# Neighbourhood attention by pairs of heads and grid rows: row-tiled scores, column-tiled values, weights scaled before their transposes, bias tables laid out by the host

### What does this kernel compute?

```python
def one_row(args):
    r, q_row = args
    r0 = jnp.clip(r - kh // 2, 0, rows - kh)
    k_band = lax.dynamic_slice_in_dim(kg, r0, kh, axis=1)
    v_band = lax.dynamic_slice_in_dim(vg, r0, kh, axis=1)
    ...
    bias = jnp.where(col_ok[None, :, None, :], bias, -jnp.inf)
    s_loc = jnp.einsum('bqhd,brkhd->bhqrk', q_row, k_band).astype(jnp.float32) + bias
    s_ctx = jnp.einsum('bqhd,bchd->bhqc', q_row, k_ctx).astype(jnp.float32)
    s = jnp.concatenate([s_loc.reshape(bsz, heads, GRID_W, n_loc), s_ctx], -1)
    p = jax.nn.softmax(s, axis=-1).astype(v.dtype)
```

### What was edited?

The unit becomes a group `d` of two grid rows of one head pair (8 groups), and the 128 queries of a matmul are 2 rows of one head where they were 1 row of two heads. `scores` is done in two halves of 512 keys; in each, head 0 uses rows 0 to 63 of the array and head 1 rows 64 to 127, each into a bank of its own. The exponentials, the division by the sum (now on the weights, by GpSimd, L788 of the changed kernel) and the transposes of group `d` come one group later than its scores. `values` has its operands swapped: head 0 writes output partitions 0 to 63 and head 1 64 to 127, 64 columns of the array each, and the result is already turned. The host lays out the whole bias per core and group (128 x 2 x 768 values), SyncE loads it into `bm` (one buffer), and GpSimd's tables and masks go. The zeros that are stored to `u_dram` now come from `prt`. Core of the diff:

```diff
+        UNITS = NB * OROWS // 2
+        QP = 2 * GW
...
-        held = []
         for p in range(NB):
             for kind in ("k", "v", "q"):
-                piece(kind, p, between=held)
-                held = []
+                piece(kind, p)
+                if kind == "k" and p:
+                    ORDER.append(("output", 2 * p - 2))
             ORDER.append(("turn values", p))
-            for i in range(OROWS):
-                u = OROWS * p + i
-                ORDER.append(("scores", u))
-                if u:
-                    ORDER.append(("turn output", u - 1))
-                piece(*rest.pop(0), between=[("turn weights", u)])
-                if i == OROWS - 1 and p + 1 < NB:
-                    held = [("values", u)]
-                elif u == 0:
-                    ORDER.append(("values", u))
-                else:
-                    piece(*rest.pop(0), between=[("values", u)])
-        ORDER.append(("turn output", UNITS - 1))
+            for r in range(2):
+                d = 2 * p + r
+                ORDER.append(("scores", (d, 0)))
+                piece(*rest.pop(0))
+                if r and d > 1:
+                    ORDER.append(("output", d - 2))
+                ORDER.append(("scores", (d, 1)))
+                if d:
+                    ORDER.append(("turn weights", (d - 1, 0)))
+                ORDER.append(("exp", (d, 0)))
+                piece(*rest.pop(0))
+                if d:
+                    ORDER.append(("turn weights", (d - 1, 1)))
+                ORDER += [("exp", (d, 1)), ("bias", d + 1), ("scale", (d, 0))]
+                piece(*rest.pop(0))
+                ORDER.append(("scale", (d, 1)))
+                if d:
+                    ORDER.append(("values", d - 1))
+        piece(*rest.pop(0))
+        ORDER += [("output", UNITS - 2), ("turn weights", (UNITS - 1, 0))]
+        piece(*rest.pop(0))
+        ORDER.append(("turn weights", (UNITS - 1, 1)))
+        piece(*rest.pop(0))
+        ORDER.append(("values", UNITS - 1))
+        piece(*rest.pop(0))
+        ORDER.append(("output", UNITS - 1))
...
-            qbd = sb(cx, "qbd", [P, 2, OROWS, P])
...
+            qs = sb(cx, "qs", [P, 2, OWN])
             bm = sb(cx, "bm", [P, 2, NEAR])
-            ss = sb(cx, "ss", [P, NEAR])
+            ss = sb(cx, "ss", [P, 2, NEAR])
...
+
+                    def bias(d):
+                        after(sp_, psc_read, 2 * d)
+                        sp_.dma_start(bm[:, :, LC:], a["bias"][d]).then_inc(bm_in, 16)
+                    bias(0)
...
+                        if what == "bias" and n < UNITS:
+                            bias(n)
...
-                    def bias(u):
-
-                        after(pool, nm_done, u - 1)
-                        first = NKH - 1 - OROWS - u % OROWS
-                        g.tensor_tensor(bm[:, u % 2, LC:].rearrange("p (a b) -> p a b", b=GW), bt[:, first:first + KROWS, :],
-                                        rowm[:, u % OROWS, :].unsqueeze(2).to_broadcast([P, KROWS, GW]), ALU.add).then_inc(bm_done, 1)
...
-                        g.memset(qbd[:, :, :, :], 0.0).then_inc(zeroed, 1)
+                        g.memset(prt[:, :, :], 0.0).then_inc(zeroed, 1)
...
                                 zeros()
-                                table(0)
-                            if n == 4:
-                                pool.wait_ge(vec_land, 80)
-                                pool.wait_ge(zeros_out, 32)
-                                masks(0)
-                                bias(0)
-                        if what == "scores" and n + 1 < UNITS:
-                            if (n + 1) % OROWS == 0:
-                                masks((n + 1) // OROWS)
-                            bias(n + 1)
-                            if (n + 2) % OROWS == 0 and n + 2 < UNITS:
-                                table((n + 2) // OROWS)
+                        if what == "scale":
+                            d, h = n
+                            q = row_stat[:, d % 2, h, :]
+                            pool.wait_ge(inv_done, 2 * d + h + 1)
+                            g.tensor_scalar(pr[:, h, :], pr[:, h, :], q[:, 4:5], None, ALU.mult).then_inc(scaled, 1)
...
-                            p, i = divmod(n, OROWS)
+                            d, c = n
+                            p, r = divmod(d, 2)
                             pe.wait_ge(near_read, max(all_read("q", p), all_read("k", p)))
-                            after(pe, nm_done, n)
-                            for c in range(2):
-                                mm = pe.matmul(psc[:, c, :], qbd[:, p % 2, i, :], kt[:, p % 2, c * CH:(c + 1) * CH], start=True, stop=True)
+                            after(pe, psc_read, 2 * d + c)
+                            for h in range(2):
+                                x = slice(DH * h, DH * h + DH)
+                                mm = pe.matmul(psc[:, h, :], qs[x, p % 2, r * QP:(r + 1) * QP], kt[x, p % 2, c * CH:(c + 1) * CH], start=True, stop=True)
                             mm.then_inc(s_mm, 1)
                         elif what == "turn weights":
-                            pe.wait_ge(exp_done, n + 1)
-                            after(pe, pt_read, 2 * n)
-                            pe.wait_ge(vk_read, 2 * (n // OROWS + 1))
+                            d, h = n
+                            pe.wait_ge(scaled, 2 * d + h + 1)
+                            after(pe, pt_read, 2 * turned)
+                            pe.wait_ge(vk_read, 2 * values_turned)
                             for c in range(NEAR // P):
-                                mm = pe.transpose(ppt[:, c // 4, (c % 4) * P:(c % 4 + 1) * P], pr[:, n % 2, c * P:(c + 1) * P], ident[:, :])
+                                mm = pe.transpose(ppt[:, c // 4, (c % 4) * P:(c % 4 + 1) * P], pr[:, h, c * P:(c + 1) * P], ident[:, :])
                             mm.then_inc(p_mm, 1)
+                            turned += 1
                         elif what == "values":
-                            pe.wait_ge(pt_read, 2 * (n + 1))
-                            after(pe, on_done, n)
+                            d = n
+                            pe.wait_ge(pt_read, 4 * (d + 1))
+                            after(pe, yb_done, d - 1)
                             for c in range(NEAR // P):
-                                mm = pe.matmul(po[:, 0:P], prt[:, n % 2, c * P:(c + 1) * P], vk[:, n // OROWS % 2, c, :],
-                                               start=(c == 0), stop=(c == NEAR // P - 1))
+                                for h in range(2):
+                                    x = slice(DH * h, DH * h + DH)
+                                    mm = pe.matmul(po[x, d % 2 * QP:(d % 2 + 1) * QP], vk[:, d // 2 % 2, c, x], prt[:, h, c * P:(c + 1) * P],
+                                                   start=(c == 0), stop=(c == NEAR // P - 1))
                             mm.then_inc(pv_mm, 1)
-                        elif what == "turn output":
-                            pe.wait_ge(on_done, n + 1)
-                            after(pe, yb_done, n)
-                            pe.transpose(po[:, P:2 * P], on[:, n % 2, :], ident[:, :]).then_inc(ot_mm, 1)
...
+                                after(act, s_mm, 4 * (t - 1))
+                                ins = s_.mul(qs[:, t % 2, :], src, DH ** -0.5)
...
+                        elif what == "exp":
+                            d, h = n
+                            act.wait_ge(nm_done, 2 * d + h + 1)
+                            after(act, p_mm, 2 * (d - 1) + h + 1)
+                            q = row_stat[:, d % 2, h, :]
+                            s_.activation(pr[:, h, :], ss[:, h, :], ACT.Exp, bias=q[:, 2:3], accum_out=q[:, 3:4]).then_inc(exp_done, 1)
...
+                            d, c = n
+                            dve.wait_ge(s_mm, 2 * d + c + 1)
+                            if c == 0:
+                                dve.wait_ge(bm_in, 16 * d + 16)
+                                dve.wait_ge(zeroed, 3)
+                                after(dve, exp_done, 2 * d)
                             dve.nop(nofuse=True)
-                            st(v.tensor_tensor_reduce(ss[:, :], psc[:, :, :].rearrange("p a b -> p (a b)"), bm[:, n % 2, :], 1.0,
-                                                   -3e38, ALU.add, ALU.max, q[:, 0:1]))
-                            v.tensor_scalar(q[:, 1:2], q[:, 0:1], -1.0, None, ALU.mult).then_inc(nm_done, 1)
+                            x = slice(c * CH, (c + 1) * CH)
+                            for h in range(2):
+                                ins = v.tensor_tensor_reduce(ss[:, h, x], psc[:, h, :], bm[:, h, x], 1.0, -3e38, ALU.add, ALU.max,
+                                                             row_stat[:, d % 2, h, c:c + 1])
+                                dve_steps.add(ins) if h == 0 else ins.then_inc(psc_read, 1)
+                            if c == 1:
```

(35 more changed lines are left out.)

92 lines of the change are left out of this document (29 added, 63 removed).

### Where does the old version spend its time?

One profiled execution on the slowest core, in us unless ns is written; L12 is line 12 of the kernel. 1 busy time (PEld: TensorE's weight loads), 2 busy tenths in 40 slices (PEclk: granted clock), 3 DMA queues, 4 the chain that ended last, 5 costly groups with the idle time before them and its releaser, 6 DMA issues. The chain is left out here.

```text
span 1089.8 us, 16381 instructions; the slowest of 8 cores (1072.6 to 1089.8 us)
## 1 busy us (share of the span) xinstructions
PE 941.0 (86%) x5986; PEld 822.5 (75%) x5986; DVE 657.0 (60%) x1137; ACT 526.0 (48%) x1017; POOL 450.7 (41%) x337
## 2 busy tenths in 40 slices
PE   4668889789989999979997989989989769996796
PEld 1228778678878878979897888879968757775784
DVE  4746862783742642354554682764946847988586
ACT  5546646443555645343445736637446243222451
POOL 0435312231231232253453562743825224776582
PEclk9759899999999999989999998989989879999898
DMA  9937543443453534469644242233320255540481
GB/s 267 338 138 231 171 140 126 144 130 103 143 171 128 166 109 134 136 204 309 209 138 126 70 127 68 96 100 117 88 69 20 107 188 181 186 155 1 122 270 39
DMA packets 88030, 157.05 MB, mean 144 GB/s; under 512 B 9864, under 2 KB 53706, under 8 KB 86797
## 3 DMA queue, kind: packets, MB, share of 16 engines
q1 hardware_dynamic: 85902, 148.27, 43.0%
q0 software_dynamic: 2048, 7.73, 1.9%
HBM read 123.47 MB, written 32.51 MB: 143 GB/s over the span
## 5 line engine op out<-in xcount | busy, mean ns | idle before, releaser
L184 PE MATMUL pb<-uh,wh 128*128 128x260 f32 x768 | 229.2, 298 | 5.7 <-POOL ul L1328 4.5
L186 PE MATMUL pb<-uh,wl 128*128 128x260 f32 x768 | 222.7, 290 | 0.0
L185 PE MATMUL pb<-ul,wh 128*128 128x260 f32 x768 | 222.5, 290 | 0.0
L184 PE MATMUL pp<-uh,wh 128*128 128x256 f32 (+2 forms) x544 | 177.7, 327 | 18.9 <-DVE wl L967 9.0
L782 POOL TENSOR_TENSOR wl<-wide,wh 128x1024 fp32r<-128x1024 f32 x28 | 68.4, 2442 | 262.7 <-ACT wh L877 262.7
L185 PE MATMUL pp<-ul,wh 128*128 128x256 f32 (+2 forms) x544 | 172.1, 316 | 0.0
L186 PE MATMUL pp<-uh,wl 128*128 128x256 f32 (+2 forms) x544 | 172.0, 316 | 0.0
L184 PEld LDWEIGHTS pb<-uh,wh 128*128 128x128 f32 x768 | 150.7, 196 | 11.1 <-DVE wl L1476 6.0
L185 PEld LDWEIGHTS pb<-ul,wh 128*128 128x128 f32 x768 | 151.4, 197 | 0.7 <-issue 0.2
L186 PEld LDWEIGHTS pb<-uh,wl 128*128 128x128 f32 x768 | 150.7, 196 | 0.0
L1328 POOL TENSOR_TENSOR ul<-ur,uh 128x260 fp32r<-128x260 f32 x120 | 103.7, 887 | 82.4 <-ACT uh L1410 58.5
(11 more groups left out here) (281 smaller groups left out, 2037.5 us busy)
## 6 DMA issues: line engine op xcount, KB each, us to landing
wide<-in_w_in SPq DMA_DIRECT2D x58, 512.0 KB, 3.9
ur<-u_dram SPq DMA_DIRECT2D x60, 260.0 KB, 3.2
wm<-in_w_mod SPq DMA_DIRECT2D x8, 1024.0 KB, 10.0
wide<-in_x SPq DMA_DIRECT2D x16, 512.0 KB, 4.1
u_dram<-tok SPq DMA_DIRECT2D x32, 256.0 KB, 2.4
wide<-in_near SPq DMA_DIRECT2D x10, 512.0 KB, 8.0
wide<-in_lru_gate SPq DMA_DIRECT2D x8, 640.0 KB, 6.5
filt_dram<-filt POOLq DMA_DIRECT2D x18, 256.0 KB, 3.9
```

What stands on the lines that cost most here:

```text
L184: pe.matmul(bank, wh, xh, start=first, stop=False)
L185: pe.matmul(bank, wh, xl, start=False, stop=False)
L186: return pe.matmul(bank, wl, xh, start=False, stop=last)
```

### How fast was the old version?

| | us |
|---|---|
| runs of the kernel before | 1096.93, 1105.18, 1125.28 |
| median | 1105.18 |
| the profiled execution, its own time | 1091.58 |
| span of its slowest core (core 3) | 1089.8 |
| spans of the eight cores | 1072.6 to 1089.8 |
| near stage on core 3, first piece to first matmul of the next stage | 386.6 (from 81.33 to 467.95) |

### What happened to the run time?

New time over old: 0.967, so faster.

The changed kernel takes 1060.8 us (median of five runs), the kernel before 1096.9 beside it: a ratio of 0.967, 95% interval 0.9635 to 0.971. The forecast was 1053 us in a range of 1030 to 1082. The profiled execution took 1060.09 us, the span of its slowest core (core 2) is 1058.2.

A forecast was written before the change was run, and what follows sets the result against it. No single bound: VectorE at the start, TensorE and VectorE waiting on each other among the convolutions, TensorE after. Savings 7.5 + 14.9 + 24.6 = 47.0 us from 1091.6 gave 1044.6; plus 8 for run spread, 1053 us, range 1030 to 1082.

The forecast's parts named there:

- the start: Start of the near stage: TensorE's wait for GpSimd's low part, behind table, mask and bias, goes; saves 7.5 us (4 to 9).
- the convolutions' stretch: 179.8 to 238.7 us, groups 0 and 1: VectorE's list is the longer; 44 us (37.7 to 50), saving 14.9.
- the rest: 238.7 to 463.8 us, behind the convolutions: shorter scores and values, idle time and slow clock reduced, 4 us new waits; saves 24.6.
- Values and scores: TensorE's tiled matmuls work side by side: values 28.5 to 14.2 us, scores 27.4 to 13.7.
- the first rival: Row tiles run one after the other, scores keep 27.4 us: 1063 us, or 1075 if columns don't overlap either; chance 0.16.
- going in and out: TensorE entering and leaving tiled matmul groups: 0.23 us a group, 24 groups, 5.5 us in all.
- the prediction's reckoning: By the skill's drain rule, a step into tiles costs 0.16 us where the row has 0.09: 1.7 us worse over 24 groups.
- GpSimd's scaling: GpSimd scaling one head's weights ahead of TensorE's transposes: 1.6 us each, 3.2 for two heads, leaving 2.9 us of cover.
- The bytes: Bias loads on SyncE's queue: eight of 384 KB for four of 480, some 3 us each, priced at nothing.
- the third rival: Weights land late behind the bias on SyncE's queue, some 10 us in each of seven groups: slower, 1130 us; chance 0.03.
- The wait ahead of the next stage stays: End of the near stage: TensorE's wait before the next stage's first matmul is unchanged, put at nothing.
- The second rival: VectorE becomes the bound everywhere, TensorE waiting at the single `psc`, 3 us in six later groups: 1071 us; chance 0.15.

The follow-up runs named there:

- the doubled load: Changed kernel with each bias loaded twice, first into a buffer nobody reads (16 loads of 768 KB for 8): 1065.1 us, ratio 0.967.

### Why was the prediction near, step by step?

The sum took 47.0 us off the profiled execution; the stage lost 38.0 by the medians, and 31.3 on the slowest cores of the two profiles (386.6 to 355.3). So the sum's 1044.6 us missed the profiled 1060.1 by 15.5. Nine of these are its terms: 0.8 of the start, 5.4 of the convolutions' stretch, 3.0 of the rest, less 0.1 gained between. Most of the remainder is that the slowest core was one with a late start (66.6 us) and a lower clock behind it, which the sum did not have. The 8 us that I added for runs longer than a profiled one hid half of the miss, and that was luck: four of the changed kernel's five runs lie within 1.3 us of the profiled one. The gain itself was forecast as 4.7% and is 3.3%.

- *Values and scores.* Side by side, as taken; the first rival falls. In the rest they brought 14.5 us where the sum had 16.6 (10.3 + 10.7 - 4.4): values 10.0 for 9.1, scores 4.7 for 7.5. The groups themselves stayed under 0.23 us for going in and out (0.20 and 0.11), but a half's neighbours grew by 0.06 and 0.09, which makes 0.35 with its own 0.20. The Trainium skill, TensorEngine Tiling (Array Packing), section Key Properties, would by the prediction's reckoning have had 1.3 less than I for 19 groups, 15.3. The 14.5 are nearer to that, and so is such a half (0.30 by that reckoning); but TensorE's busy time, with what the clock costs, fell by 16.6, and what is missing came back as idle time, so the stretch alone doesn't decide between the two.
- *The start.* 6.7 for 7.5; with the bias alone 5.6.
- *The convolutions' stretch.* This step failed: "I take 44", with 50 as the far end; it is 49.4, so it saved 9.5 us and not 14.9. The lists of work were right to 1 us: VectorE's 42.5 (42.2 busy on core 7), TensorE's 37.7 (38.1 busy where ScalarE scales and the clock is 1.00). What I left out is the order within VectorE's queue: the reading of a bank behind a convolution and statistics, one wait of 7 us, and the slow clock after it. With the order changed it took 43.7.
- *The rest.* 21.6 for 24.6. TensorE's busy time fell as the sum had it, by 18.0 (215.0 to 197.0, medians) for 16.6 of tiles - 1.9 + 0.4 + 3 of clock = 18.1; how the 18.0 divide between work and clock isn't measured. Its idle time ahead of the wait for the next stage went from 10.5 to 5.0 us, where the sum had 4; the wait itself grew by 1.9. The exponential's waits went; the new ones are the values for `prt`, 4.9, and tokens, 4.5.
- *GpSimd's scaling*, "I take 1.6": 3.0. With that nearly all of the 2.9 us of cover for the turning should have gone; yet no turning waited for it, and the 1.7 us of waits there end with VectorE's copies of turned weights. The whole price of scaling on GpSimd is 1.7 to 3.5 us of the stage.
- *The bytes*, "eight loads of 384 KB": 768 KB, 6.3 us to landing. A wrong figure without a price, as the doubled load shows; by the same run the third rival falls for the groups.
- *The wait ahead of the next stage stays*: it does not, 5.7 us for the 3.8 of the kernel before. The new order ends the stage with a piece and not with values, so the copy and the store of the last gate (from 426.39 to 428.49 on core 7) follow TensorE's last product, and the next stage starts behind the store. This term was put at nothing, and is 1.9 of the 3.0 that the rest fell short.
- *The second rival* named the mechanism, but for the six later groups; it happened in the other stretch, and once: the long wait at the single `psc` is there, and not in the six later groups, which have none over 1 us.

### What carries over to other kernels?

When a stretch has two engines with lists of nearly the same length, the sum of a list says little: read in which order the slower one's queue stands at the moment the other waits, and move what nobody waits for behind it. A TensorE wait of some microseconds has a second price, the low clock behind it. Work moved to GpSimd can be charged to VectorE, by operation: here low parts and some small operations were held beside GpSimd's low parts, statistics (0.69 us) never; ask which operations meet and who starts first. At the end of a stage, ask which store lands last and what TensorE does meanwhile.

### What was not expected of the hardware?

GpSimd's one-tensor product with a factor for each partition took 2.84 us at the least (128x1024), longer than its two-tensor product for the same job mostly did (1.89 to 2.88, mean 2.07; a subtraction of two tensors 2.38). A lead of GpSimd over VectorE of 0.05 us went with an operation of 3.4 us in place of 1.2 and a start of the stage over 3 us longer. And after one idle wait of 7.0 us TensorE ran 3.8 us at 0.54 of its clock, and after the 2.5 us wait that ended at 278 us it ran 4.6 us at 0.63, scores taking 1.92 us in place of 1.06.
